# A decoder layer on one core: the head of its attention and the border to its output projection in another order

## The chip, the core and the metric

The kernel runs on one core of one Trainium2 chip. The metric is the device time of one execution in microseconds. Three runs of the kernel before took 1400.11, 1399.2 and 1398.51 us; their median is 1399.2.

## The reference

One inference step of a hybrid decoder layer, for a prompt of 1,024 positions and for 8 samples of 8 new positions each, whose past of 1,024 positions lies in a paged cache (pages of 128 positions, found over a page table). The width is 1,024.

```
xn = rmsnorm(x); z = xn @ w_in            # columns: q, k, v of 4 heads, then u, va
s_m = q_m . k_m / 8 + bias(distance)      # m = 0, 1: two score maps per head, causal
a = softmax(s_0) - lambda * softmax(s_1)
o = rmsnorm_per_head(a @ v) * (1 - 0.2)
g = u * (tril(W) layernorm(va) + b)       # in chunks of 128 positions
x = x + rmsnorm(concat(o, g) @ w_out)
x = x + rmsnorm(convffn(rmsnorm(x)))      # w_up, causal conv of width 3, silu gate, w_down
```

## The kernel before

TensorE does all products. The large weights and their inputs are split into a high and a low part, so a projection consists of three products (high by high, high by low, low by high) that are summed in a bank of PSUM.

**Input projection.** 90 jobs (list at L410 to 426) run in the order va, u, k with the gates, q with the key rows, v. A job has 24 matmuls (L1936) into bank n % 8 (L429), and ScalarE or VectorE takes the bank when it is done. The last 18 jobs make the values, the last nine of them those of heads 2 and 3; the very last makes the samples' rows.

**Attention.** 32 steps, one for each of four heads and eight blocks of 128 queries. Block b sees b + 1 blocks of keys, so a step is one to eight blocks wide; the last head goes from wide to narrow (L451). A step i is: scores for both maps (TensorE, `scores`, banks 0 and 1 for the first, 2 and 3 for the second map); the row maxima with the bias added (VectorE, `near_max`, and in steps wider than one bank `far_max` for the rest); two exponentials (ScalarE, `exponent`, into prob0 and prob1); the mix of the two maps by lambda (VectorE, `mix`); the transposition of the mix (TensorE, `turn`); its copy out of PSUM (ScalarE, `take_turned`); the product with the values (TensorE, `weigh`); a square for the norm (ScalarE, `out_square`), the factors (GpSimd, L1279 to 1286) and the normed output (VectorE, `out_norm`). The scores of step i wait for both exponentials of step i - 1, since all steps use the same banks.

Between these, the samples' attention runs in pieces: a key page is transposed (`turn_key`), copied to kt by ScalarE (even pages) or VectorE (odd ones) (`take_keys`), and multiplied by the samples' queries (`smp_scores`); `own_scores` takes the new positions' own keys. The transposes of keys, of mixes and of outputs share two banks, 4 and 5, in turn (`ring`). GpSimd copies the gated part into `res` (L1277) after the last job.

**Output projection.** Nine tiles of rows (L2151). A tile multiplies eight slices k of 128 inputs by w_out; each slice takes six matmuls (L2147). Rows of w_out are loaded as wo_raw[k] and split into wo_hi (ScalarE, `split_w_out`) and wo_lo (VectorE). The tile's input is split in the same way: `split_ahead` copies res to act_lo, `split_rest` makes the low part, `split_place` the high one. The first tile takes the slices in the order 5, 4, 3, 2, 1, 6, 7, 0 (`FIRST_K`), after all turns and weighings of attention; the samples' last turn stands ahead of slice 0.

**What sets the order.** Each engine works off its own queue in order, and the order is written out by hand: ScalarE's from L1026, VectorE's from L1610, TensorE's from L2094. Loads and stores stand on the sync engine's queue from L758: key unit 0, the stores of the values, key unit 1, then units of four key pages and sample values of eight pages in turns, w_out and the gains. Engines wait for each other by counting semaphores. Memory is laid out by hand too: res lies where the high part of the input is, kt, prob0 and the second key buffer where its low part is (L237 to 242), and so can be written only once the jobs are done with them; two slices of w_out (6 and 7) take the place of the bias.

## Time and profile before

| what | value |
|---|---|
| median of three runs | 1399.2 us |
| profiled execution, its own time | 1397.16 us |
| its span in the trace | 1395.4 us |
| granted TensorE clock, mean | 0.995 |
| TensorE busy | 1362.7 us, 98% of the span |
| TensorE weight loads (beside it) | 1224.6 us, 88% |
| VectorE busy | 701.6 us, 50% |
| ScalarE busy | 465.0 us, 33% |
| GpSimd busy | 166.0 us, 12% |
| chain that ended last | TensorE 91%, VectorE 2%, ScalarE 2%, issue 2%, queues and DMA 2% |

The profiled execution is the one that the trace shows. Its time is the span and 1.76 us around it. Busy shares are means over all stages, and the stages have different limits: what an edit is worth is read from the stage that it stands in. In the rows below a time is in microseconds from the start of the span. In a timeline, a row is a run of equal instructions: start, busy time, engine, line, operation, output and inputs, their shape, the count, and in brackets the idle time of the engine ahead of it and what ended that. The granted clock of 1.00 is 2.4 GHz, 0.50 is 1.2 GHz.

### The profile page before, as it was taken

The numbers are of one execution on the slowest core, as the hardware profiler recorded it, in microseconds if no ns is written. First come the engines' busy times: TensorE is split into PE (matmuls) and PEld (weight loads), VectorE is DVE, ScalarE is ACT, GpSimd is POOL, SyncE is SP. The second block draws the span as 40 slices with busy tenths as digits, with TensorE's granted clock in tenths as the row PEclk, the third lists the DMA queues.
The fourth block names the chain that finished last, engine by engine and source line by source line (L and its number), as shares of the span: only waits on it lengthen the run. The fifth ranks groups of instructions, "written<-read, shape, count | busy, mean of one in ns | idle before, by whom it ended". The sixth has DMA issues, their size and how long they took to land.

```text
span 1395.4 us, 22368 instructions
## 1 busy us (share of the span) xinstructions
PE 1362.7 (98%) x8646; PEld 1224.6 (88%) x8646; DVE 701.6 (50%) x1168; ACT 465.0 (33%) x780; POOL 166.0 (12%) x322
## 2 busy tenths in 40 slices
PE   7999999979999899999999999999999999999997
PEld 6999999956667688899898989898989899999986
DVE  6333422166868655454546363645454536354555
ACT  5421021045757544343131323132323232232332
POOL 2254000022222121120000000000000000000003
PEclk9999999999999999999999999999999999999999
DMA  7102023165664623132011111111020202011117
GB/s 263 62 31 65 31 76 98 53 181 169 208 189 175 197 90 121 68 114 69 23 61 30 60 30 60 30 47 43 21 69 15 75 15 75 15 60 30 46 31 132
DMA packets 93289, 112.65 MB, mean 81 GB/s; under 512 B 6428, under 2 KB 65221, under 8 KB 93221
## 3 DMA queue, kind: packets, MB, share of 16 engines
q1 hardware_dynamic: 89845, 103.60, 23.2%
q0 software_dynamic: 1136, 4.06, 1.7%
q10 hardware_dynamic: 2240, 4.06, 0.8%
q8 instruction: 44, 0.72, 0.2%
q14 instruction: 24, 0.20, 0.0%
HBM read 96.76 MB, written 14.69 MB: 80 GB/s over the span
## 4 chain that ended last, share of the span: by engine, by line
PE 91%; DVE 2%; issue 2%; ACT 2%; SPq 1%; DMA 1%; POOL 1%; ACTq 0%; DVEq 0%; POOLq 0%
PE PS L2192 37%; PE PS L1936 17%; PE PS L2256 16%; PE PS L2147 7%; PE PS L2017 2%; PE PS L1992 2%; PE PS L2271 2%; PE PS L2286 2%; PE PS L2040 2%; PE PS L2086 1%; PE PS L2063 1%; PE PS L1922 1%; PE PS L2007 1%; PE PS L2139 1%; PE PS L2071 1%
## 5 line engine op out<-in xcount | busy, mean ns | idle before, releaser
L2192 PE MATMUL PS<-act_lo,wu_hi 128*128 128x364 f32 (+1 forms) x1056 | 346.4, 328 | 0.0
L2192 PE MATMUL PS<-act_hi,wu_hi 128*128 128x364 f32 (+1 forms) x1056 | 346.0, 328 | 0.2 <-DVE wu_lo L1747 0.2
L2192 PE MATMUL PS<-act_hi,wu_lo 128*128 128x364 f32 (+1 forms) x1056 | 346.0, 328 | 0.0
L2192 PEld LDWEIGHTS PS<-act_hi,wu_hi 128*128 128x128 f32 x1056 | 198.6, 188 | 1.0 <-DVE wu_lo L1747 0.5
L2192 PEld LDWEIGHTS PS<-act_lo,wu_hi 128*128 128x128 f32 x1056 | 198.1, 188 | 0.4
L2192 PEld LDWEIGHTS PS<-act_hi,wu_lo 128*128 128x128 f32 x1056 | 198.4, 188 | 0.0
L1733 DVE TENSOR_TENSOR y_acc<-y_acc,PS 128x512 f32<-128x512 f32 x162 | 111.1, 686 | 116.1 <-PE PS L2256 116.1
L2256 PE MATMUL PS<-wd_hi,g_hi 128*128 128x512 f32 x324 | 130.1, 401 | 0.0
L2256 PE MATMUL PS<-wd_lo,g_hi 128*128 128x512 f32 x324 | 128.0, 395 | 0.0
L2256 PE MATMUL PS<-wd_hi,g_lo 128*128 128x512 f32 x288 | 114.0, 396 | 0.0
L1154 ACT CAST g_hi<-conv 128x1088 fp32r<-128x1088 f32 x21 | 23.2, 1105 | 245.6 <-PE PS L2256 189.6
L1756 DVE SCALAR_TENSOR_TENSOR conv<-h_gate,cwi,conv 128x1023 f32<-128x1023 f32 x22 | 28.3, 1284 | 140.7 <-ACT conv L1142 140.7
L1325 POOL COPY stT<-hsw 128x32 f32 (+1 forms) x22 | 12.6, 572 | 700.4 <-DVE conv L1767 658.5
L1936 PE MATMUL PS<-act_hi,w_hi 128*128 128x364 f32 (+1 forms) x288 | 95.8, 333 | 0.0
L1936 PE MATMUL PS<-act_lo,w_hi 128*128 128x364 f32 (+1 forms) x288 | 94.4, 328 | 0.0
L1936 PE MATMUL PS<-act_hi,w_lo 128*128 128x364 f32 (+1 forms) x288 | 94.4, 328 | 0.0
L1936 PE MATMUL PS<-w_hi,act_hi 128*128 128x256 f32 x288 | 82.8, 288 | 2.3 <-DVE act_lo L1384 2.3
L1936 PE MATMUL PS<-w_hi,act_lo 128*128 128x256 f32 x288 | 81.8, 284 | 0.0
L1936 PE MATMUL PS<-w_lo,act_hi 128*128 128x256 f32 x288 | 81.3, 282 | 0.0
L2256 PEld LDWEIGHTS PS<-wd_hi,g_hi 128*128 128x128 f32 x324 | 60.8, 188 | 21.4 <-DVE y_acc L1733 8.2
L2256 PEld LDWEIGHTS PS<-wd_lo,g_hi 128*128 128x128 f32 x324 | 60.9, 188 | 12.3
L1756 DVE SCALAR_TENSOR_TENSOR conv<-h_up,cwi,conv 128x1023 f32<-128x1023 f32 x21 | 26.9, 1281 | 86.1 <-ACT conv L1142 86.1
(268 smaller groups left out, 2383.5 us busy)
## 6 DMA issues: line engine op xcount, KB each, us to landing
wu_raw<-in_w_up_dram SPq DMA_DIRECT2D x44, 512.0 KB, 3.8
kpage<-in_cache_k_dram SPq DMA_DIRECT2D x64, 256.0 KB, 2.9
vpage<-in_cache_v_dram SPq DMA_DIRECT2D x64, 256.0 KB, 3.0
wd_raw<-in_w_down_dram SPq DMA_DIRECT2D x22, 512.0 KB, 5.3
w_raw<-in_w_in_dram SPq DMA_DIRECT2D x20, 512.0 KB, 4.7
wo_raw<-in_w_out_dram SPq DMA_DIRECT2D x8, 512.0 KB, 5.5
x_res<-in_x_prompt_dram SPq DMA_DIRECT2D x8, 512.0 KB, 4.2
out_dram<-x_mid SPq DMA_DIRECT2D x8, 512.0 KB, 2.9
```

Source lines behind the costliest of these rows:

```text
L1154: nc.scalar.copy(g2_hi[e][:, NS:] if last else g_hi[:, e, NS:], conv[:, 1, :]).then_inc(g_hi_ready, 1)
L1733: nc.vector.tensor_tensor(dst, dst, PS[:, 6 + half, :], ALU.add).then_inc(ybank_free, 1)
L1756: nc.vector.scalar_tensor_tensor(conv[:, half, NS + 1:], h[:, NS:NTOK - 1], w1, conv[:, half, NS + 1:], ALU.mult, ALU.add).then_inc(tap1_r ...
L1936: mm = nc.tensor.matmul(out, lhs, rhs, start=(i == 0), stop=(i == len(pairs) - 1))
L1992: mm = nc.tensor.matmul(score_cols(i, m)[:, c:e], qT[d, h, qs], kT[d, h, NS + c:NS + e], start=True, stop=True)
L2017: mm = nc.tensor.matmul(PS[:, out_bank(i), 0:DV], at_sb[:, i % 2, P * k:P * k + P], v_all[:, k, DV * h:DV * h + DV], start=(k == 0), stop= ...
L2040: mm = nc.tensor.transpose(PS[:, ring_bank("key", n), P * h:P * h + P], kpage[u % 2][:, p, P * h:P * h + P], ident[:])
L2147: mm = nc.tensor.matmul(PS[:, Y_BANK[t % 2] + half, :], a[:, k, wide(TILES[t])], w[:, 512 * half:512 * half + 512], start=(first and j == ...
L2192: mm = nc.tensor.matmul(PS[:, 3 * half + c, 0:kept(c)], a[:, half, k, :], b[:, k, KEPT[c]], start=(j == 0), stop=(j == len(parts) - 1))
L2256: mm = nc.tensor.matmul(PS[:, 6 + half, :], g, w[:, e, 512 * half:512 * half + 512], start=(j == 0), stop=(j == len(parts) - 1))
L2271: nc.tensor.matmul(PS[:, LAST_BANK[t % 4] + half, :], g, w[:, e, 512 * half:512 * half + 512], start=(j == 0), stop=False)
L2286: mm = nc.tensor.matmul(PS[:, LAST_BANK[t % 4] + half, :], g, w[:, 512 * half:512 * half + 512], start=False, stop=(e == 1 and j == len(pa ...
```

## The change

At the head of attention:

- The last nine value jobs begin with the samples' rows instead of ending with them, and the last four jobs use only banks 6 and 7. TensorE makes the scores of steps 0 and 1 ahead of the last job.
- VectorE makes lambda, places the samples' queries and takes the maxima of steps 0 and 1 before it takes the last job (`ahead`). ScalarE's exponential for lambda comes after the q jobs, not after the va jobs.
- ScalarE goes to the exponentials of step 0 as soon as the last job is done; the wait for the stores of the values stands at the first split of w_out, in step 28.
- The own scores move from step 1 to step 0 and into bank 6, their exponential from step 2 to step 1. Key pages 0 and 1 are transposed in step 0, 2 and 3 in step 1, 4 to 7 in step 2 (before: 0 to 3 in step 0, then two a step).
- Steps 1, 3, 11 and 19 use the second bank of each map. For a step whose bank the step before did not use (2, 3, 4, 12, 20, and the steps with a second bank), VectorE takes a first maximum, or both far maxima, ahead of the mix of the step before (`early`).
- Key unit 1 has a buffer of its own, `kpage1_first`, in the space of the second sample value buffer, and is loaded before the values are stored. Value load 1 waits for eight key transposes. GpSimd's copies into res wait for six maxima.

At the border:

- ScalarE and VectorE split slices 3, 5 and 4 of w_out in steps 28 and 29, and slice 2 in step 30.
- Slices 6 and 7 are loaded into space of the queries and keys, ahead of the last value load and after all scores; the gains go where these slices were.
- The first tile's input is split in three pieces (slices 4 and 5, 0 to 3, 6 and 7) instead of two.
- The tile's products stand between the last turns and weighings: slice 5, turn 30 and weigh 29, slice 4, turn 31, slice 3, weigh 30, slices 2, 1 and 6, weigh 31, slice 7, the samples' turn, slice 0. The two last turns go to banks 1 and 0.

The diff, cut to its core (VectorE's functions move up in the text unchanged, but for the bank of the own scores):

```diff
         if kind in ("va", "v"):
-            jobs += [(kind, g, half, 0, s) for s in range(STEPS)]
+            order = range(STEPS) if (kind, half) != ("v", 1) else [STEPS - 1, *range(STEPS - 1)]
+            jobs += [(kind, g, half, 0, s) for s in order]
...
-    bank_of = [4 + n % 4 if n < STEPS else n % 8 for n in range(len(jobs))]
+    bank_of = [4 + n % 4 if n < STEPS else n % 8 if n < len(jobs) - 4 else 6 + n % 2 for n in range(len(jobs))]
...
+    def second_bank(i):
+        return i in (1, 3, QB + 3, 2 * QB + 3)
...
+    def early(i):
+        return last_user(i, 1 if second_bank(i) else 0) < i - 1
...
-        return P if width(i) == 5 else 0
+        return P if width(i) == 5 else 512 if second_bank(i) else 0
...
-        return range(4) if i == 0 else range(2 * i + 2, min(2 * i + 4, 4 * 2 * NB))
+        return range(2 * i, 2 * i + 2) if i < 2 else range(4, 8) if i == 2 else range(2 * i + 2, min(2 * i + 4, 4 * 2 * NB))
...
-    WO_SPLIT = [3, 2, 5, 4, 1, 6, 7, 0]
+    WO_SPLIT = [3, 5, 4, 2, 1, 6, 7, 0]
     FIRST_K = [5, 4, 3, 2, 1, 6, 7, 0]
+    PIECES = [slice(4, 6), slice(0, 4), slice(6, KD)]
+    PIECE_OF = [1, 1, 1, 1, 0, 0, 2, 2]
...
             elif b == 0:
                 sp.wait_ge(gated_kept, AG)
+            else:
+                sp.wait_ge(kturn_ready, 8)
...
         load_keys(0)
+        sp.wait_ge(job_ready, first_of[len(GROUPS) - 1])
+        load_keys(1)
...
-        load_keys(1)
         for pr in range(NB // 2 - 1):
...
+        sp.wait_ge(score_ready, 2 * NSTEP)
+        load_w_out(range(6, KD))
         load_values(NB - 1)
         sp.wait_ge(nmax_ready, 2 * NSTEP)
-        load_w_out(range(6, KD))
...
         for n in range(STEPS - 3, STEPS):
             take_job(n)
-        act.wait_ge(lam_step, 3)
-        nc.scalar.activation(lam_exp, lam_sum, ACT.Exp).then_inc(lam_exp_ready, 1)
...
+        act.wait_ge(lam_step, 3)
+        nc.scalar.activation(lam_exp, lam_sum, ACT.Exp).then_inc(lam_exp_ready, 1)
...
-        def split_ahead(t, ks=slice(0, KD)):
-            if t == 0:
+        def split_ahead(t, piece=0):
+            if t == 0 and piece == 0:
+                act.wait_ge(gated_kept, AG)
+                act.wait_ge(kturn_ready, 4 * 2 * NB - 1)
+                act.wait_ge(turn_ready, turns_before(NSTEP - 3))
+            if t == 0 and piece == 1:
                 act.wait_ge(sscore_ready, 4 * NB)
-                act.wait_ge(gated_kept, AG)
-            if t == 0 and ks.start == 0:
+                act.wait_ge(ot_taken, NSTEP // OB - 1)
+            if t == 0 and piece == 2:
+                act.wait_ge(turn_ready, turns_before(NSTEP - 2))
+                act.wait_ge(sat_ready, 2 * (NB // 2 - 1))
...
+            if k == WO_SPLIT[0]:
+                act.wait_ge(rows_stored, 16 * STEPS)
...
-        act.wait_ge(rows_stored, 16 * STEPS)
-        act.wait_ge(dve_took, n_dve)
-        for i in range(2):
-            act.wait_ge(krow_stored[i], 16 * ((STEPS + 1 - i) // 2))
+        act.wait_ge(job_ready, len(jobs))
+        exponent(0, 0)
+        exponent(0, 1)
         for i in range(NSTEP):
             if i >= 3:
                 out_square(i - 3)
             if i >= 2:
                 take_turned(i - 2)
+            if i == NSTEP - 3:
+                split_w_out(4)
+            if i == NSTEP - 2:
+                split_w_out(2)
+            if i == NSTEP - 1:
+                split_place(0, 0)
...
                     take_keys(n)
-            exponent(i, 0)
-            exponent(i, 1)
-            if i == 2:
+            if i >= 1:
+                exponent(i, 0)
+                if i == NSTEP - 1:
+                    split_ahead(0, 1)
+                exponent(i, 1)
+            if i == 1:
                 own_exponent()
             if i in SMP_STEP:
                 smp_take(SMP_STEP.index(i))
...
-            if i == 29:
+            if i == NSTEP - 4:
                 split_w_out(3)
-            if i == 30:
-                split_w_out(2)
+                split_w_out(5)
+            if i == NSTEP - 2:
+                split_ahead(0, 0)
+        split_ahead(0, 2)
+        take_turned(NSTEP - 2)
+        split_place(0, 1)
+        split_w_out(1)
         out_square(NSTEP - 3)
-        take_turned(NSTEP - 2)
-        split_ahead(0, slice(4, KD))
-        split_w_out(5)
-        take_turned(NSTEP - 1)
-        split_place(0, slice(4, KD))
-        split_ahead(0, slice(0, 4))
-        split_w_out(4)
-        out_square(NSTEP - 2)
-        split_place(0, slice(0, 4))
-        split_w_out(1)
         smp_exponent(NB // 2 - 1, 1)
         part_exponent(NB // 2 - 1)
         split_w_out(6)
+        split_place(0, 2)
+        take_turned(NSTEP - 1)
         split_w_out(7)
+        out_square(NSTEP - 2)
         out_square(NSTEP - 1)
         split_w_out(0)
+        split_ahead(1)
+        split_place(1)
...
-        split_ahead(1)
         take_out(NSTEP // OB - 1)
-        split_place(1)
         split_ahead(2)
...
         pool.wait_ge(job_ready, len(jobs))
+        pool.wait_ge(nmax_ready, 2 * 3)
...
+        def ahead():
+            dve.wait_ge(lam_exp_ready, 1)
+            nc.vector.tensor_scalar(lam_dif, lam_exp[:, 1:2], LAM_INIT, None, ALU.subtract).then_inc(lam_step, 1)
+            dve.wait_ge(lam_step, 4)
+            nc.vector.tensor_tensor(neg_lam, lam_dif, lam_exp[:, 0:1], ALU.subtract).then_inc(lam_ready, 1)
+            place_queries()
+            dve.wait_ge(sel_loaded, 32)
+            dve.wait_ge(lam_ready, 1)
+            nc.vector.scalar_tensor_tensor(row_coef, select_sb[:, 65:66], neg_lam, select_sb[:, 64:65],
+                                           ALU.mult, ALU.add).then_inc(rowcoef_step, 1)
+            nc.vector.tensor_scalar(gain_col, gain_col, 1.0 - LAM_INIT, None, ALU.mult).then_inc(rowcoef_step, 1)
+            dve.wait_ge(bias_loaded, 16)
+            dve.wait_ge(bias_zero, 1)
+            for i in range(2):
+                for m in range(2):
+                    near_max(i, m)
         for n, (kind, g, half, f, c) in enumerate(jobs):
             if g > split - 1 and g + 1 < len(GROUPS) and g + 1 > split:
...
+            if n == len(jobs) - 1:
+                ahead()
...
+            if i >= 2 and early(i):
+                if wide_step(i):
+                    far_max(i, 0)
+                    far_max(i, 1)
+                else:
+                    near_max(i, 0)
             if i >= 1:
                 mix(i - 1)
             if i in ZERO_STEP and i >= 28:
                 zero_values()
-            if i == 2:
-                dve.wait_ge(bias_zero, 1)
+            if i == NSTEP - 3:
+                split_w_out(3)
+                split_w_out(5)
+                split_w_out(4)
             for m in range(2):
-                if wide_step(i):
+                if wide_step(i) and not early(i):
...
-                near_max(i, m)
+                if i >= 2 and (wide_step(i) or not early(i) or m == 1):
+                    near_max(i, m)
...
-            if i == 30:
-                split_w_out(3)
+            if i == NSTEP - 2:
+                split_rest(0, 0)
+                split_w_out(2)
+        smp_softmax(NB // 2 - 1, 1)
+        split_rest(0, 1)
+        split_rest(0, 2)
         mix(NSTEP - 1)
         zero_values()
-        split_rest(0, slice(4, KD))
-        split_w_out(2)
-        split_w_out(5)
-        split_rest(0, slice(0, 4))
-        out_norm(NSTEP - 3)
-        smp_softmax(NB // 2 - 1, 1)
-        split_w_out(4)
         split_w_out(1)
-        out_norm(NSTEP - 2)
         smp_factors(NB // 2 - 1)
         split_w_out(6)
+        out_norm(NSTEP - 3)
         split_w_out(7)
-        out_norm(NSTEP - 1)
+        out_norm(NSTEP - 2)
         split_w_out(0)
         split_rest(1)
+        out_norm(NSTEP - 1)
+        take_rows(NB // 2 - 1)
         split_rest(2)
-        take_rows(NB // 2 - 1)
...
-            if i == 4:
-                pe.wait_ge(own_biased, NB // 2)
-            if i in (QB + 4, 2 * QB + 4):
+            if i in (QB + 3, 2 * QB + 3):
                 pe.wait_ge(sat_taken, 2 * (i // QB))
                 pe.wait_ge(orows_ready, i // QB)
...
+            for j, (c, e) in enumerate(parts):
+                user = last_user(i, 1 if second_bank(i) else j)
+                if user >= 0:
+                    pe.wait_ge(prob_ready, 2 * user + 2)
                 for m in range(2):
...
+        for n in range(STEPS, len(jobs)):
+            if n == STEPS + 1:
+                pe.wait_ge(ws_taken, 2)
+            if n == len(jobs) - 1:
+                for b in range(4):
+                    pe.wait_ge(*bank_last[b])
+                scores(0)
+                scores(1)
+            project(n)
...
         def weigh(i):
             h, n = i // QB, width(i)
             pe.wait_ge(at_taken, turns_before(i + 1))
+            if i == 0:
+                pe.wait_ge(own_biased, NB // 2)
             if 1 <= i < NSTEP - 2:
...
         for i in range(NSTEP):
-            scores(i)
+            if i >= 2:
+                scores(i)
...
+            if i == 0:
+                pe.wait_ge(v_kept, 2)
+                pe.wait_ge(*bank_last[OWN_BANK])
+                own_scores()
+                pe.wait_ge(*bank_last[SMP_BANK])
             if i == 1:
-                pe.wait_ge(v_kept, 2)
-                own_scores()
                 smp_scores(0)
             if i >= 1:
                 smp_scores(i)
-            if i >= 2:
-                weigh(i - 2)
-            if i >= 1:
-                turn(i - 1)
+            if i < NSTEP - 1:
+                if i >= 2:
+                    weigh(i - 2)
+                if i >= 1:
+                    turn(i - 1)
             if i in SMP_STEP:
...
-        turn(NSTEP - 1)
-        weigh(NSTEP - 2)
-        weigh(NSTEP - 1)
...
                     pe.wait_ge(wo_lo_ready, WO_SPLIT.index(k) + 1)
-                    pe.wait_ge(act_ready, 1 if j < 2 else 2)
+                    pe.wait_ge(act_ready, ready_split(0, PIECE_OF[k]))
+                if t == 0 and j == 0:
+                    pe.wait_ge(ot_taken, NSTEP // OB - 1)
+                    pe.wait_ge(at_taken, turns_before(NSTEP - 2))
+                if t == 0 and j == 1:
+                    turn(NSTEP - 2)
+                    weigh(NSTEP - 3)
+                if t == 0 and j == 2:
+                    turn(NSTEP - 1)
+                if t == 0 and j == 3:
+                    weigh(NSTEP - 2)
+                if t == 0 and j == KD - 2:
+                    weigh(NSTEP - 1)
```

## Rows read from the trace of the kernel before

**Rows 1.** Windows by stage: window, length, busy (count) PE PEld DVE ACT POOL, clock, DMA share, GB/s.

```profile
284.00:453.00 169.00, 155.65 (x1470) 107.14 (x1468) 123.34 (x345) 105.02 (x280) 36.66 (x81) 0.98 0.60 189
453.00:495.00 42.00, 37.70 (x461) 28.12 (x459) 24.29 (x55) 25.16 (x56) 7.12 (x19) 0.96 0.55 177
495.00:600.00 105.00, 105.00 (x511) 87.56 (x510) 57.12 (x61) 40.12 (x66) 17.38 (x38) 1.00 0.26 90
```

**Rows 2.** TensorE's timeline, head: start, length, what, [idle before <-releaser].

```profile
283.36 0.49 PE L1992 MATMUL PS<-kT,qT 64*128 64x128 f32 x4 [0.60 <-DVE v_all L1472]
...
286.24 1.09 PE L2040 MATMUL PS<-ident,kpage 128*128 128x128 f32 x8 [1.37 <-ACT kt L929]
...
289.70 1.23 PE L1992 MATMUL PS<-kT,qT 64*128 64x256 f32 x4 [2.36 <-ACT prob L939]
...
291.56 1.97 PE L2040 MATMUL PS<-ident,kpage 128*128 128x128 f32 x8 [0.63 <-DMA kpage<-in_cache_k_dram]
...
297.25 1.09 PE L2040 MATMUL PS<-ident,kpage 128*128 128x128 f32 x8
...
310.61 1.56 PE L1992 MATMUL PS<-kT,qT 64*128 64x512 f32 x8 [1.05 <-ACT prob L939]
```

**Rows 3.** Windows of 2 us, one in the head and one at the border.

```profile
290.00:292.00 2.00, 1.37 (x6) 0.65 (x5) 1.32 (x6) 0.00 (x0) 0.00 (x0) 0.50 0.75 241
...
474.00:476.00 2.00, 1.99 (x5) 1.00 (x3) 1.85 (x4) 2.00 (x5) 0.57 (x2) 0.50 0.76 249
```

**Rows 4.** ScalarE's timeline, head.

```profile
285.60 0.59 ACT L929 COPY kt<-PS 128x512 f32<-128x512 f32 x1 [51.02 <-DMA out_dram<-v_all]
...
287.54 1.28 ACT L939 ACT_TABLE_LOAD   x1
```

**Rows 5.** TensorE's timeline, border.

```profile
467.83 0.91 PE L2017 MATMUL PS<-v_all,at_sb 128*128 128x128 f32 x6 [0.81 <-DVE o_nrm L1511]
...
473.06 0.80 PE L2147 MATMUL PS<-wo_hi,act_hi 128*128 128x512 f32 x1 [1.40 <-DVE wo_lo L1608]
...
476.25 0.51 PE L2147 MATMUL PS<-wo_hi,act_hi 128*128 128x512 f32 x1 [0.26 <-DVE wo_lo L1608]
...
485.43 2.00 PE L2071 MATMUL PS<-c_mat,s_prob 128*128 128x64 f32 x16 [0.54 <-DVE wo_lo L1608]
...
494.04 0.50 PE L2147 MATMUL PS<-wo_hi,act_hi 128*128 128x512 f32 x1
```

**Rows 6.** Chain of waits, second output tile: start, length, what.

```profile
494.11 22.48 PE PS L2147 x96
```

**Rows 7.** VectorE's timeline, four places.

```profile
257.81 0.29 DVE L1475 COPY v_smp<-v_all 64x256 f32<-64x256 f32 x1
...
279.98 0.42 DVE L1472 COPY v_all<-PS 128x256 f32<-128x256 f32 x1 [2.40 <-PE PS L1936]
...
283.25 0.81 DVE L1475 COPY v_smp<-v_all 64x256 f32<-64x256 f32 x1
...
355.08 0.55 DVE L1480 TENSOR_REDUCE far_min<-PS 128x1 f32<-128x384 f32 x1
...
484.16 1.22 DVE L1608 TENSOR_TENSOR wo_lo<-wo_raw,wo_hi 128x1024 fp32r<-128x1024 f32 x1
```

**Rows 8.** GpSimd's timeline, head.

```profile
282.83 4.26 POOL L1277 COPY res<-uT 128x1088 f32<-128x1088 f32 x4 [58.74 <-PE PS L1936]
```

**Rows 9.** TensorE's timeline, step 13.

```profile
357.30 1.56 PE L1992 MATMUL PS<-kT,qT 64*128 64x512 f32 x8 [0.88 <-ACT prob L939]
```

**Rows 10.** ScalarE's timeline, border.

```profile
479.46 2.00 ACT L1024 CAST wo_hi<-wo_raw 128x1024 fp32r<-128x1024 f32 x2 [3.39 <-DMA wo_raw<-in_w_out_dram]
481.37 0.33 ACT L955 ACTIVATE PS<-PS,small 128x128 f32<-128x128 f32 x1
```

**Rows 11.** Sync queue's timeline, border.

```profile
456.20 17.29 SPq L752 DMA_DIRECT2D vpage<-in_cache_v_dram  x16
473.53 0.91 SPq L756 DMA_DIRECT2D wo_raw<-in_w_out_dram  x2
```

167 lines of the change are left out of this document (78 added, 89 removed).

## The prediction

> **What bounds the kernel now.** I read the table of engines by stage first. From 495 us on TensorE is busy all the time, and between 284 and 495 us, in attention and at the border to the output projection, it is not: 13.35 us idle of 169 and 4.30 of 42 [rows 1]. The change touches these two stages alone, and what follows them is TensorE's own work, so whatever the first output tile wins is still won at the end.
>
> Next I read TensorE's timeline for the idle time ahead of each instruction. From the end of the last projection job (about 282.76 us) to the scores of step 5 at 310.61 there are nine such stretches, 7.58 us together; the first, the last and the three largest stand in [rows 2]. The causes: the copy of the last values (0.60), key pages that ScalarE took late (1.37), the first exponentials (2.36), a key page from DRAM (0.63), the exponentials of step 4 (1.05). The stretch is also partly run at the lower clock: granted 0.50 from 290 to 292 us, which is 1.2 GHz of 2.4 [rows 3], after TensorE had waited. Eight key transposes take 1.97 us there and 1.09 later [rows 2]: 0.88 lost. The scores of step 1 (1.23 us) lose half, 0.6, and I add 0.1 for the own scores behind them: 1.6. ScalarE explains both large waits: it sat until 285.60 behind the stores of the values, then loaded a function table for 1.28 us [rows 4].
>
> At the border, from the scores of step 31 at 465.37 to the second output tile at 494.04, there are six stretches, 4.31 us together, the first 0.81 at 467.83, the last 0.54 at 485.43 [rows 5]. Again the clock fell, to 0.50 at 474 to 476 us [rows 3]: the first six products run from 473.06 to 475.99 (476.25 less 0.26), 2.93 us [rows 5], where six cost 1.40 at full clock (22.48 us for 96, [rows 6]): 1.5 lost.
>
> **The head, part by part.** TensorE's own work from 282.76 to 310.61 is 27.85 - 7.58 - 1.6 = 18.67 us. None of it is dropped: the scores of steps 0 and 1 move ahead of the last job, four key transposes move from step 0 to step 1 and from step 1 to step 2.
> - The two early scores cost nothing: about 1.05 us of the 18.67, paid before the last job instead of after it. Their banks 0 to 3 must be free, and with the last four jobs on banks 6 and 7 they have been for several jobs; a job lasts 2.82 us (the copy of its values is 0.42 long, with 2.40 idle ahead of it, [rows 7]).
> - The last job covers VectorE's new prelude (lambda, placing the queries, four maxima): some ten small instructions and the maxima over 128 and 256 columns fit the 2.82 us and the 1.05 of the scores, so that the first exponential waits only for the job. If they took longer, I would put it at the last two maxima, 0.8 us.
> - ScalarE no longer waits for the value stores there (that wait now stands in step 28, long after), and the table load goes to where ScalarE idles ahead of the last group. The 1.37 and 2.36 go.
> - Key unit 1 is issued before the value stores. On the sync queue it delays the first store by well under a microsecond; its reader comes long after. The 0.63 goes. A second buffer makes this safe.
> - The second value load now waits for the eighth key transpose, the GpSimd copies for the sixth maximum. Behind the copies stand the first square's factors and, through them, value load 0 on the sync queue and the key loads behind it; those are issued no later than now (value load 0 stands behind key loads there too), the factors have no cover (below).
>
> What is late next: the new order leaves one wait in each of four steps. Step 1: the second sample score needs a key copy that VectorE makes only after the own scores' softmax and a mix. Step 2: the seventh and eighth key transposes need buffers freed behind two maxima and a mix. Step 3: the weighing needs step 0's norm, which waits for GpSimd, whose four copies take 4.26 us [rows 8] and now start only after step 2's maxima. Step 5: the exponentials of step 4, as before. The trace has none of the first three. Their bounds are 0 (all covered) and the old 7.58; I take the nearest row, the wait that a step of this kind shows, 1.05 [rows 2], four times, and 0.4 for the small ones: 4.6. So step 5 starts at 279.94 + 2.82 + 18.67 + 4.6 = 306.0 instead of 310.6: **4.6 us gained**, between 0 and 9.2.
>
> Here a rule is to be weighed. The row: VectorE's copy of the sample values takes 0.29 us by itself and 0.81 while GpSimd copies [rows 7, 8], so it was held for 0.5. The Trainium skill (SBUF — State Buffer, Who interferes with whom) says that the two share a port, and that a VectorE instruction with two SBUF inputs is held, whole, by a GpSimd one that reads SBUF. That speaks against moving the copies from a quiet time into steps 2 and 3, where the mix has two SBUF inputs: by the rule up to one copy, 1.1 us, would be lost, a head of 3.5. I keep 4.6, since the copies start behind step 1's mix and last about until step 2's; 3.5 goes into the range.
>
> **Steps 11 and 19** use the second bank pair, and in steps 12 and 20 both far maxima precede the mix. The scores there already start without a wait; what can go is the wait at the next step's scores (0.88 at 357.30, and the same in the next head, [rows 9]), since one far maximum of 0.55 [rows 7] leaves the path. Twice that, less 0.3 for the later mix: **0.8**, between 0 and 1.8.
>
> **The border.** TensorE's work from 465.37 to 494.04 is 28.67 - 4.31 - 1.5 = 22.86 us, and stays. Products of the first tile now stand between the turns and weighings of steps 29 to 31.
> - The splits of w_out slices 3, 5, 4 move to steps 28 and 29: per slice 1.0 us on ScalarE [rows 10] and 1.22 on VectorE [rows 7]. VectorE has nearly five idle microseconds ahead of step 29's maxima and ScalarE three; cost nothing there, 0.3 if they slip. Slice 2 stands ahead of step 30's exponentials: 0.4 later, hidden by the tile's first products (1.4 each).
> - Slices 6 and 7 are loaded before value load 7 instead of after it. The queue issued sixteen value pages in 17.29 us and the two slices only at 473.53 [rows 11], and ScalarE then idled 3.39 us for them [rows 10]. Now they go at about 466, when all scores are done. Queued behind that new wait are value load 7 and the gains; load 7 ends 2 us later, at 475.5, and is read 10 us after that.
> - New waits: the tile's start on its bank's last copies (0.25), the turn of step 31, since a split of 1.22 stands ahead of step 30's mix now and a third of it is covered (0.8), and the last slice. For that one the weighing of step 31 comes just before the seventh slice's products; then follow a square of 0.33 [rows 10] (0.5 with the hand-over), the slice's split on ScalarE (1.0) and on VectorE (1.22), 2.7 us, against 1.4 of products: 1.3. Together 2.4.
>
> Gain 4.31 + 1.5 - 2.4 = 3.4; following the steps one after another gave 4.1; I take **3.6**, between 0 (all idle time comes back) and 5.8 (none).
>
> **Sum.** 4.6 + 0.8 + 3.6 = 9.0 us. The profiled execution took 1397.16 us (span 1395.4), so 1388.2; the median of the three runs, 1399.2, is 2.0 above it, so **1390.2**.
>
> **Rivals.**
> - *All covered*: no new wait shows. 1399.2 - 9.2 - 1.8 - 5.8 = 1382.4. For it: in attention VectorE idles for 27% and ScalarE for 38% of the time [rows 1]. Against: queues are in order, and three of the four waits in the head are chains over three engines.
> - *One half only*: the chain over ScalarE, VectorE and GpSimd sets the pace at one place. 1393.8 without the border, 1394.8 without the head. For it: every wait there ends on another engine.
> - *The change doesn't do what it says*: ahead of the last job only scores and maxima run, since the probabilities lie in space that this job still reads; the waits return one step later and the clock falls with them. 1399.2 - 0.8 = 1398.4. Against: the largest wait had causes that are really removed [rows 4].
> - *Slower: the lower clock over the whole new head.* 18.67 - 1.05 = 17.6 us of work after the last job would double: + 17.6, of which 4.6 hide in the idle time: 1390.2 + 13 = 1403.2. It decides once more than 9 us of that work run at 1.2 GHz. For it: at 290 to 292 us the granted clock is 0.50, and the new head begins with the same key transposes. The Trainium skill (TensorE: Matmul & The Clock Gate, Part 4: PE-mode transpose) says that transposes do not bring the full clock; by that rule the head could stay slow. Against: in the trace the low clock followed idle time, and it rose again over key transposes and own scores.
>
> **Chances.** Forecast (1386.5 to 1394) 0.58, all covered 0.13, one half 0.13, not what it says 0.09, slower 0.05 for the clock and 0.02 for what I don't see. A measurement of this kernel can tell some 0.2% (2.8 us) from no change: faster 0.84, same 0.09, slower 0.07. The range leaves out the last two cases and a little of the best: 1384.5 to 1396.5.
>
> **What would show it.** Right: no table load after the last job; step 5's scores 22 us after the end of the last job instead of 27.9; granted clock 1.0 throughout; the second tile 25 us after step 31's scores instead of 28.7, with ScalarE not waiting for slices 6 and 7. Wrong: a granted clock under 1 behind the last job, a wait of over 2 us in steps 1 to 3 that ends on GpSimd or VectorE, or one for slice 0.

## The result and the profile after

The changed kernel took 1389.09 us (median of 4 runs, 1388.19 to 1389.97), the one before 1399.26 us (4 runs). The ratio is 0.9927, with a 95% interval of 0.991 to 0.9944: 10.2 us faster, where 1390.2 had been forecast. In a second measurement (experiment 10) the changed kernel took 1388.85 against 1399.33 (ratio 0.9932, 0.992 to 0.9944).

The profiled execution took 1389.97 us. The page's table of engines, and the windows by stage that answer to [rows 1]:

```profile
span 1388.2 us, 22368 instructions
...
PE 1360.4 (98%) x8646; PEld 1222.2 (88%) x8646; DVE 700.8 (50%) x1169; ACT 460.8 (33%) x780; POOL 169.9 (12%) x322
...
284.00:450.00 166.00, 154.97 (x1512) 106.40 (x1514) 123.07 (x333) 106.14 (x284) 39.64 (x83) 1.00 0.61 187
450.00:490.00 40.00, 38.31 (x435) 28.88 (x427) 22.09 (x55) 22.57 (x53) 9.63 (x19) 0.96 0.60 191
490.00:600.00 110.00, 110.00 (x548) 92.77 (x547) 59.99 (x68) 40.08 (x68) 22.67 (x39) 1.00 0.30 95
```

TensorE's idle time went from 13.35 to 11.03 us in attention and from 4.30 to 1.69 at the border, and the granted clock in attention from 0.98 to 1.00. To see where the span's 7.2 us came from, I cut it at four marks that both traces have. A time in brackets is that of a second profile of the changed kernel, of experiment 10:

| stretch | before | after | difference |
|---|---|---|---|
| end of the last job but one to step 5's scores | 30.67 | 24.92 (25.34) | -5.75 (-5.33) |
| step 5's scores to step 31's scores | 154.76 | 155.95 (155.99) | +1.19 (+1.23) |
| step 31's scores to the second output tile | 28.67 | 25.30 (23.76) | -3.37 (-4.91) |
| the rest: ahead of the head, behind the border | 1181.3 | 1182.0 (1182.0) | +0.7 (+0.7) |

The first mark is, before the change, the end of that job's last product, and after it the start of the early scores. Counted from the start of the last product in both, the head's difference is -5.82 (-5.40) and the rest's +0.8. The rest's difference says little: over the changed kernel and its edits below it varies from 1180.8 to 1183.0.

So the head gained more than forecast, the steps between lost where a gain was forecast, and the border lies on either side of the forecast, by execution.

**The head.** TensorE's timeline in place of [rows 2], from the early scores on:

```profile
280.18 0.93 PE L2044 MATMUL PS<-kT,qT 64*128 64x128 f32 x8
...
284.95 1.10 PE L2114 MATMUL PS<-sk,qp 128*32 128x64 f32 x64
...
288.65 0.64 PE L2128 MATMUL PS<-kt,qp 128*32 128x256 f32 x8 [1.01 <-DVE kt L1516]
...
291.66 0.66 PE L2105 MATMUL PS<-ident,kpage_first 128*128 128x128 f32 x4 [0.24 <-ACT kt L959]
292.99 0.66 PE L2105 MATMUL PS<-ident,kpage_first 128*128 128x128 f32 x4 [0.67 <-DVE kt L1516]
...
298.44 0.68 PE L2082 MATMUL PS<-v_all,at_sb 128*128 128x128 f32 x4 [0.94 <-DVE o_nrm L1507]
...
301.68 0.66 PE L2105 MATMUL PS<-ident,kpage 128*128 128x128 f32 x4 [0.37 <-ACT at_sb L979]
...
305.10 1.56 PE L2044 MATMUL PS<-kT,qT 64*128 64x512 f32 x8 [0.72 <-ACT prob L969]
```

The brackets are to be read as a list of what is late now: the copy of key 3 in step 1, the buffers of keys 6 and 7 in step 2, the first norm in step 3, and in step 4 a copy of a turned mix (0.37) and the exponentials. That makes 3.95 us in place of 7.58. Where eight key transposes stand together they take 1.0 to 1.1 us: the clock no longer falls. The own scores (1.10 us here) had run at the low clock before, and taken 1.90:

```profile
293.45 1.90 PE L2049 MATMUL PS<-sk,qp 128*32 128x64 f32 x64
```

ScalarE starts step 0's first exponential 0.2 us after TensorE's first work behind the last job (283.99), with no table load in between:

```profile
284.19 0.37 ACT L969 ACTIVATE prob<-PS,small 128x128 f32<-128x128 f32 x1 [47.78 <-PE PS L1996]
```

**The steps.** In step 12, and in the same way in step 20, two waits stand where [rows 9] had one (the norm's is new), 1.17 us instead of 0.88. From step 12's scores to step 13's it takes 5.72 us instead of 5.12; the other half of the 0.6 is in eight key transposes, 1.37 us instead of 1.09. VectorE's timeline in step 12, first of the kernel before, then of the changed one, and TensorE's transposes and two waits of the changed one:

```profile
352.39 0.75 DVE L1504 SCALAR_TENSOR_TENSOR prob<-prob,small,prob 128x512 f32<-128x512 f32 x1
353.12 0.56 DVE L1480 TENSOR_REDUCE far_min<-PS 128x1 f32<-128x384 f32 x1
```

```profile
347.61 1.02 DVE L1476 TENSOR_REDUCE far_min<-PS 128x1 f32<-128x384 f32 x2 [0.54 <-PE PS L2044]
...
349.00 0.75 DVE L1500 SCALAR_TENSOR_TENSOR prob<-prob,small,prob 128x512 f32<-128x512 f32 x1
...
347.94 1.37 PE L2105 MATMUL PS<-ident,kpage 128*128 128x128 f32 x8
...
350.33 0.91 PE L2082 MATMUL PS<-v_all,at_sb 128*128 128x128 f32 x6 [0.45 <-DVE o_nrm L1507]
...
352.39 1.56 PE L2044 MATMUL PS<-kT,qT 64*128 64x512 f32 x8 [0.72 <-ACT prob L969]
```

Step 12's scores start at 352.18 before and at 346.67 after. Before, the mix of step 11 ran while VectorE waited for them: it started 0.2 us after they did. Now two far maxima wait for the scores, with 0.54 us of idle time, and the mix starts 2.3 us after them; norm, maxima and exponentials follow it. The longer transposes have a like cause one step earlier: the fifth waits for ScalarE's copy of the turned mix of step 10 (at 348.12). That copy stands in ScalarE's queue behind step 11's second exponential, and VectorE makes the maximum for it later than before, behind the mix of step 10.

**The border.** TensorE's timeline in place of [rows 5], the clock behind its one long wait, and the sync queue in place of [rows 11]:

```profile
461.05 0.49 PE L2044 MATMUL PS<-kT,qT 64*128 64x128 f32 x4
...
463.01 0.47 PE L2214 MATMUL PS<-wo_hi,act_hi 128*128 128x512 f32 x1 [0.31 <-ACT res L993]
...
476.20 2.00 PE L2136 MATMUL PS<-c_mat,s_prob 128*128 128x64 f32 x16 [1.37 <-DVE wo_lo L1604]
...
486.35 0.50 PE L2214 MATMUL PS<-wo_hi,act_hi 128*128 128x512 f32 x1
```

```profile
480.00:482.00 2.00, 2.00 (x15) 1.32 (x16) 0.00 (x0) 0.09 (x1) 0.00 (x0) 0.50 0.04 8
```

```profile
461.61 0.81 SPq L785 DMA_DIRECT2D wo_raw<-in_w_out_dram  x2
463.19 8.41 SPq L781 DMA_DIRECT2D vpage<-in_cache_v_dram  x8
```

The tile starts 2.0 us after the scores of step 31, and of six waits two are left: 0.31 at its start (0.46 in the second profile), 1.37 for the last slice. Slices 6 and 7 are issued 0.6 us after the last scores, and ScalarE has no wait on a load here any more. The last wait was followed by a granted clock of 0.50. That is what parts the two profiles: up to the samples' turn both take 15.15 us, from there 10.15 with the low clock and 8.61 without it.

### The profile page after: what moved, and what is told of

Read it like the earlier page. It is cut to its first block, busy times and chain, and to the rows that moved or that the text cites. A ratio compares the mean times of both kernels' runs of the same rounds, so it can differ in the third digit from the quotient of the medians.

```text
span 1388.2 us, 22368 instructions
## 1 busy us (share of the span) xinstructions
PE 1360.4 (98%) x8646; PEld 1222.2 (88%) x8646; DVE 700.8 (50%) x1169; ACT 460.8 (33%) x780; POOL 169.9 (12%) x322
## 4 chain that ended last, share of the span: by engine, by line
PE 92%; DVE 2%; issue 2%; ACT 1%; POOL 1%; DMA 1%; SPq 0%; ACTq 0%; DVEq 0%; POOLq 0%
PE PS L2271 37%; PE PS L1996 17%; PE PS L2335 16%; PE PS L2214 7%; PE PS L2082 2%; PE PS L2044 2%; PE PS L2350 2%; PE PS L2365 2%; PE PS L2105 2%; PE PS L2151 1%; PE PS L2128 1%; PE PS L2070 1%; PE PS L1982 1%; PE PS L2206 1%; DMA x_in<-in_x_prompt_dram 1%
```

## The experiments

Twelve runs follow, eleven of edited kernels and one of the changed kernel again. "25.34" below is always the first stretch of the table (end of the last job but one to step 5's scores), by which the heads are compared: six of the edited kernels, and the changed one in its second profile, have 25.34 or 25.35.

**1. The head and the steps alone.** The whole border is set back: slices' order, splits, the place of the products, the order of the loads of slices 6 and 7, but not their place in memory (core of the edit):

```diff
-        sp.wait_ge(score_ready, 2 * NSTEP)
-        load_w_out(range(6, KD))
         load_values(NB - 1)
         sp.wait_ge(nmax_ready, 2 * NSTEP)
+        load_w_out(range(6, KD))
...
+        turn(NSTEP - 1)
+        weigh(NSTEP - 2)
+        weigh(NSTEP - 1)
```

> The change without its border: the head of attention and the steps as changed, the output projection's first tile after the last weighings as before. My theory, by the two traces: the head gains 5.75 us (step 5's scores start 24.9 us after the end of the last job but one instead of 30.7), steps 12 and 20 give back 0.6 each, and the border gains the rest by itself, 3.4 us. Then this kernel is 4.5 us faster than the one before, about 1394.7, and its stretch from step 31's scores to the second tile is again 28.7 us with a granted clock of 0.50 at its start. Rival, the two halves aren't independent (the border's idle time came from a late head, or the head's gain is lost again at the old border, where loads of w_out slices 6 and 7 set the end): the border stretch grows beyond 30 us and the kernel is 0 to 2 us faster than before.

Measured: 1396.7 us (10 runs, 1393.97 to 1398.45) against 1400.03, ratio 0.9978 (0.9968 to 0.9987): 3.3 us, between my theory (4.5) and the rival (0 to 2). The head came as in the changed kernel (25.34), the steps lost their 1.2, but the border took 32.79 us instead of 28.67. TensorE, ScalarE and the sync queue show why:

```profile
480.84 0.51 PE L2202 MATMUL PS<-wo_hi,act_hi 128*128 128x512 f32 x1 [3.04 <-DVE wo_lo L1592]
...
478.48 1.99 ACT L1056 CAST wo_hi<-wo_raw 128x1024 fp32r<-128x1024 f32 x2 [6.74 <-DMA wo_raw<-in_w_out_dram]
...
451.86 19.49 SPq L781 DMA_DIRECT2D vpage<-in_cache_v_dram  x16
471.39 0.91 SPq L785 DMA_DIRECT2D wo_raw<-in_w_out_dram  x2
```

The sixteen value pages start 4.3 us earlier than in [rows 11], but end only 2.1 us earlier. Behind them come the slices, which ScalarE could split at 478.48, 1.0 us earlier than in [rows 10]. The head's gain ran into a transfer whose end does not move with it. TensorE's six waits at the border are 6.8 us instead of 4.3; the rest of the longer border goes with a second stretch at a low clock, behind the wait of 3.04 (0.56 from 482 to 484 us). In this execution nothing of the gain was left; the median kept 3.3. Why the sixteen loads took 19.5 us here and 17.3 before stays open.

**2. Slices 6 and 7 loaded late.** Of the whole change only this order is set back (the first five lines of the diff above).

> The changed kernel with the loads of w_out slices 6 and 7 back behind value load 7. My theory, from the run without the border: the queue is busy with sixteen value pages until about 471 us however early attention ends, the slices land at about 477 to 478, and the first tile, which now reaches slice 6 at 472, waits for them: 5 to 8 us of idle time ahead of slice 6, and a low clock behind it. The kernel is 5 to 9 us slower than the changed one, 1394 to 1398: most of what head and border gain together. Rival: the slices' loads share the DMA engines with the value pages in either order, and only 2 to 3 us are lost.

Measured: 1398.57 us (10 runs) against 1398.85, ratio 0.9999 (0.9989 to 1.0009). One swap in a queue takes the whole gain away, and 0.6 us more than the far end of my expectation. TensorE, ScalarE and the clock:

```profile
479.98 0.80 PE L2214 MATMUL PS<-wo_hi,act_hi 128*128 128x512 f32 x1 [7.51 <-DVE wo_lo L1604]
...
477.62 1.04 ACT L1062 CAST wo_hi<-wo_raw 128x1024 fp32r<-128x1024 f32 x1 [8.45 <-DMA wo_raw<-in_w_out_dram]
...
480.00:482.00 2.00, 2.00 (x5) 1.61 (x6) 1.34 (x2) 0.44 (x3) 1.39 (x2) 0.50 0.02 8
```

The earlier the tile gets to slice 6, the longer it waits for it. In the three kernels with the old order of loads ScalarE gets the slices between 477.6 and 479.5 us, whether the last scores are at 465.4 or at 461.0 to 461.7. The reverse, the two loads moved alone in the kernel before, was not run.

**3. Steps 11 and 19 on the first banks.**

```diff
-        return i in (1, 3, QB + 3, 2 * QB + 3)
+        return i in (1, 3)
```

> The changed kernel with steps 11 and 19 back on the first banks (steps 1 and 3 keep the second). My theory: in steps 12 and 20 both far maxima stand ahead of the mix of the step before and wait for their scores, so the mix, which ran in that wait before, runs behind it; that costs 0.6 us in each. Taken away, the scores of step 13 start 0.6 earlier and those of step 21 another 0.6: 1.2 us faster than the changed kernel. Rival, as the prediction had it: the second bank gains 0.4 in each of the two steps, and without it the kernel is 0.8 us slower than the changed one.

Measured: 1387.62 us, ratio to the kernel before 0.9913 (0.9897 to 0.993). From step 5's to step 31's scores it takes 154.75 us, as before the change (154.76), and 1.24 less than the second profile of the changed kernel. The wait is that of [rows 9] again:

```profile
353.18 1.56 PE L2044 MATMUL PS<-kT,qT 64*128 64x512 f32 x8 [0.88 <-ACT prob L969]
```

The second bank in these steps is a loss of 0.6 us each, as the reading of VectorE's timeline had it, and not a gain.

**4. The wait for slice 0 behind the samples' turn.** The turn does not read the slice, but TensorE waited for the slice ahead of it.

```diff
+                if t == 0 and j < KD - 1:
+                    pe.wait_ge(wo_lo_ready, WO_SPLIT.index(k) + 1)
                 if t == 0:
-                    pe.wait_ge(wo_lo_ready, WO_SPLIT.index(k) + 1)
...
                     smp_turn(NB // 2 - 1)
+                    pe.wait_ge(wo_lo_ready, WO_SPLIT.index(k) + 1)
                 mm = out_products(t, k, j == 0, j == KD - 1)
```

> The changed kernel with one wait moved: TensorE waits for the low part of slice 0 behind the samples' turn instead of ahead of it (the turn doesn't read it). My theory: the 1.37 us that TensorE idles at 474.83 are this wait alone, and the low clock at 478 to 482 us, which follows it, is its consequence. Then the idle time goes (the turn takes 2.3 us, the slice is ready 1.4 us after its start), the granted clock stays 1.00, six products take 1.4 us instead of 2.4, and the kernel is about 3 us faster than the profiled execution of the changed kernel and 1.4 to 3 faster than its median. Rival: the turn has to wait for the norm of step 30 or another late result as well, and the idle time stays above 1 us with the low clock behind it: no change.

Measured: 1388.02 us, ratio 0.9921 (0.9905 to 0.9938). The bracket ahead of the turn is gone:

```profile
475.44 1.90 PE L2136 MATMUL PS<-c_mat,s_prob 128*128 128x64 f32 x16
```

Step 31's scores to the second tile: 22.34 us, 1.42 less than the second profile (23.76) and 2.96 less than the first profile (25.30). The medians alone would not have shown it: 1388.02 lies 0.8 below 1388.85, taken on another chip, and the runs overlap.

**5. GpSimd's copies at the end of the last job.**

```diff
         pool.wait_ge(job_ready, len(jobs))
-        pool.wait_ge(nmax_ready, 2 * 3)
```

> The changed kernel without GpSimd's wait for six maxima: its four copies start at the end of the last job, 8 us earlier, and run beside the own softmax and the mix of step 0. Theory one, by the Trainium skill's rule on the shared port (SBUF, who interferes with whom): the mix of step 0, whose two inputs lie in SBUF, is held until a copy of 1.05 us ends; it then takes up to 1.4 us instead of 0.35, the second sample score waits up to 2 us instead of 1.0, and the head is 0 to 1 us slower. Theory two, no holding: the mix takes 0.35, and the weighing of step 1, which waits 0.94 us for the first norm behind the copies, no longer waits; the head is up to 0.9 us faster.

Measured (one profile): 1389.28 us; the head takes 25.42. VectorE and GpSimd:

```profile
287.78 1.12 DVE L1496 SCALAR_TENSOR_TENSOR small<-small 128x1 f32<-128x1 f32 x1
...
284.69 4.20 POOL L1321 COPY res<-uT 128x1088 f32<-128x1088 f32 x4 [59.81 <-PE PS L1995]
```

Both theories were half right. Not the mix was held, but the small instruction ahead of it, which multiplies columns of one number per partition: 1.12 us instead of 0.22, ending at 288.90, with the last copy. The second sample score then waits 1.91 us instead of 1.0. Against that the weighing of step 1 waits 0.54 instead of 1.36. The sum is zero. The Trainium skill (SBUF — State Buffer, Who interferes with whom) says that a VectorE instruction with two SBUF inputs is held as a whole by a GpSimd one that reads SBUF: this trace agrees (0.9 us), and it holds for an instruction of one column, too. In the changed kernel the copies run from 292.52 to 296.72, between two mixes, and hold nothing.

**6. The scores of steps 0 and 1 behind the last job.**

```diff
-                scores(0)
-                scores(1)
             project(n)
+            if n == len(jobs) - 1:
+                scores(0)
+                scores(1)
```

> The changed kernel with the scores of steps 0 and 1 behind the last job instead of ahead of it. My theory: what the scores' place buys is that maxima and exponentials of step 0 are ready when the last job ends. Behind it, VectorE's prelude waits for the scores, ScalarE's first exponential comes 1.5 to 2 us later, and so do the mix of step 0, the copy of key 3 and the second sample score: the wait there grows from 1.0 to about 2.5 us, and step 5's scores start 1 to 2 us later, counted from the end of the last job but one (24.9 to 25.4 in the runs so far). Rival: the gain of the head came from ScalarE alone, freed from the stores and the table load; the old order had the scores there too; then nothing changes, within 0.3 us.

Measured (one profile): 1388.77 us, beside 1388.85 for the changed kernel on the same chip. The rival was right: nothing changes. ScalarE's first exponential and the first wait:

```profile
284.40 0.37 ACT L969 ACTIVATE prob<-PS,small 128x128 f32<-128x128 f32 x1 [47.72 <-DVE small L1485]
...
288.86 0.64 PE L2129 MATMUL PS<-kt,qp 128*32 128x256 f32 x8 [1.01 <-DVE kt L1516]
```

The first exponential has to wait for the last job in either order, since its output lies in space that the job reads. With the scores behind it, the exponential waits for a maximum instead, and starts 0.27 us after TensorE's first work of step 0 (284.13) where it was 0.20. The wait in step 1 is the same 1.01.

**7. ScalarE's wait for the stores of the values in its old place.**

```diff
         act.wait_ge(job_ready, len(jobs))
+        act.wait_ge(rows_stored, 16 * STEPS)
         exponent(0, 0)
```

> The changed kernel with ScalarE's wait for the stores of the values back in its old place, ahead of the first exponential. The last run left the place of the scores without effect, so the head's 5.3 us must have another cause. My theory: it is this wait (with the table load). The stores land about 2 us after the last job, so the first exponential comes at 286.5 instead of 284.2, and what hangs on it (mix of step 0, copy of key 3, second sample score) comes 2 us later: step 5's scores start 27 to 27.5 us after the end of the last job but one instead of 25.3. Rival: the wait is absorbed by the idle stretches that are left (4.4 us): under 0.5.

Measured (one profile): 1390.33 us; the head takes 27.57 instead of 25.34. ScalarE, TensorE and the clock:

```profile
286.39 0.37 ACT L969 ACTIVATE prob<-PS,small 128x128 f32<-128x128 f32 x1 [50.38 <-DMA out_dram<-v_all]
...
287.81 1.94 PE L2106 MATMUL PS<-ident,kpage 128*128 128x128 f32 x8 [2.16 <-ACT kt L959]
...
288.00:290.00 2.00, 2.00 (x12) 1.55 (x15) 0.25 (x2) 1.07 (x4) 0.00 (x0) 0.50 0.45 133
```

Both halves of the old picture come back, the idle time and the low clock behind it: 2.2 of the head's 5.3 us hang on this one wait.

**8. One more table load.**

```diff
         nc.scalar.activation(lam_exp, lam_sum, ACT.Exp).then_inc(lam_exp_ready, 1)
+        nc.scalar.activation(small[:, 244:246], lam_sum, ACT.Gelu_apprx_tanh)
```

> The changed kernel with one more small activation of the other function table behind lambda's exponential, so that the table has to be loaded again ahead of the first exponential of step 0 (its output is not used). My theory: the load of 1.28 us stands on the path then: the first exponential ends 1.3 us later, and step 5's scores start 26.3 to 26.6 us after the end of the last job but one instead of 25.3. Rival: the load is made while ScalarE waits for the last job, or is absorbed: no change.

Measured (one profile): 1388.94 us, the head 25.34. The load is there, but beside the last job:

```profile
283.04 1.28 ACT L970 ACT_TABLE_LOAD   x1 [44.60 <-DVE small L1486]
284.71 0.37 ACT L970 ACTIVATE prob<-PS,small 128x128 f32<-128x128 f32 x1 [0.38 <-PE PS L1997]
```

It starts when VectorE's maximum is there and ends 0.38 us before the job does. So the early scores may have a use: the maximum that they make early lets a load hide, which this kernel, with lambda's exponential moved, no longer has. That the load would show with the scores behind the job is argued only; it was not tried.

**9. The key transposes in their old places.**

```diff
-        return range(2 * i, 2 * i + 2) if i < 2 else range(4, 8) if i == 2 else range(2 * i + 2, ...
+        return range(4) if i == 0 else range(2 * i + 2, ...
```

> The changed kernel with the key transposes in their old places (keys 0 to 3 in step 0, then two a step). My theory: in the old order the third and fourth transposes need the two banks back, whose copies ScalarE makes behind the first exponentials; TensorE then waits 1 to 1.5 us in step 0, and step 2 gets shorter by its two waits (0.24 and 0.67). Net 0 to 1 us slower. Rival: keys 2 and 3 are copied earlier so, the wait at the second sample score (1.0) goes, and the head is up to 1 us faster.

Measured (one profile): 1389.69 us, the head 25.49. The waits move, and the end of the head hardly does (0.15 us):

```profile
284.74 1.09 PE L2105 MATMUL PS<-ident,kpage 128*128 128x128 f32 x8 [0.50 <-ACT kt L959]
...
298.23 0.68 PE L2082 MATMUL PS<-v_all,at_sb 128*128 128x128 f32 x4 [2.82 <-DVE o_nrm L1507]
```

In place of the waits of steps 1 and 2 (1.92 us) stand two, together 0.82, in steps 0 and 2, and the weighing of step 1 waits 2.82 instead of 1.36. That is the sign of one chain that sets the end of the head: what is won ahead of the first norm is lost in the wait for it.

**10. The changed kernel again.**

> The changed kernel itself once more, to stand beside the next two on the same chip. Theory one: the low clock behind the wait for slice 0 (478 to 482 us, 1.6 us lost) comes in some executions only, since two other kernels with the same 1.37 us of idle time kept 1.00 there; the runs then spread over some 2 us and the profile may show either. Theory two: it comes always, and the profile shows 0.50 behind that wait again. Median expected 1388.5 to 1390.

Measured: 1388.85 us (6 runs, five of them between 1388.31 and 1389.5, one at 1393.07). Theory one: the same idle time, and the clock stays up:

```profile
476.91 2.00 PE L2136 MATMUL PS<-c_mat,s_prob 128*128 128x64 f32 x16 [1.36 <-DVE wo_lo L1604]
...
480.00:482.00 2.00, 2.00 (x40) 1.65 (x42) 0.00 (x0) 0.76 (x2) 0.00 (x0) 1.00 0.13 47
```

Eight profiles have this wait, of 1.35 to 1.37 us. In six the clock behind it is 1.00 (this one and experiments 3 and 5 to 8), in two it is 0.50 for some microseconds (the first one and experiment 9). Neither of my theories had a cause for it. The first wait for a norm differs too, 1.36 against 0.94 in the first profile. GpSimd's power for the norm shows a cause, in the first profile and in experiment 3 (1.36, too):

```profile
297.07 0.56 POOL L1329 TENSOR_TENSOR small<-small 128x1 f32<-128x1 f32 x1
```

```profile
298.09 0.94 POOL L1329 TENSOR_TENSOR small<-small 128x1 f32<-128x1 f32 x1
```

VectorE's mix of step 2, with two inputs in SBUF, starts 0.03 us ahead of it in the first case and 0.11 in the second, and there GpSimd is the one that is held. In the second profile the mix is 0.11 ahead as well, and the power takes 0.94. The two meet within a tenth of a microsecond, and an execution falls on one side or the other; as the profile's times on GpSimd are rough, the order is argued, the 0.4 us is measured.

**11. Both edits, steps and wait.** The diffs of 3 and 4 together.

> The changed kernel with steps 11 and 19 back on the first banks and the wait for slice 0 behind the samples' turn. My theory: the two edits are in different places and add up: 1.2 us in the steps, 1.4 at the border, 2.6 us faster than the changed kernel, about 1386.5, and never a low clock at the border. Rival: the border takes up what the steps give, since loads of w_out or values are pinned to the queue; then it is 1.4 us faster at most.

Measured: 1385.59 us, ratio to the kernel before 0.9906 (0.9892 to 0.992), 3.3 below the changed kernel on the same chip. The stretches are 25.34, 154.75 and 22.35: they add up to the 2.65 us that experiments 3 and 4 showed by themselves. The medians differ by 0.6 us more than that; in the two profiles, 1.25 us more lie outside the three stretches, where no edit is.

**12. And the first norm.** With 11, step 3 is back on the first banks, and the copies are split:

```diff
-        return i in (1, 3)
+        return i in (1,)
...
         pool.wait_ge(job_ready, len(jobs))
-        pool.wait_ge(nmax_ready, 2 * 3)
         for g in range(AG):
+            if g == AG // 2:
+                pool.wait_ge(nmax_ready, 2 * 3)
             nc.gpsimd.tensor_copy(res[:, 4 + g, 0:NTOK], uT[:, g, :]).then_inc(gated_kept, 1)
```

> As the last one, and in the head: step 3 is back on the first banks too, and two of GpSimd's four copies run at the end of the last job, two behind the sixth maximum. My theory: the weighing of step 1 (waits of 0.94 to 1.36 us) hangs on the first norm, which stands on VectorE behind a maximum that waits for step 3's scores, and on GpSimd behind 4.2 us of copies. Both gone, the wait falls below 0.3, and the head is about 1 us shorter (24.0 us from the end of the last job but one to step 5's scores): 1385.5. Two copies at the start end at 286.3, ahead of VectorE's small instruction that one of four held for 0.9 us. Rival: step 3's scores, now in the bank that step 2's exponentials read, wait for them, and the wait only moves one instruction on: same time as the last one.

Measured: 1384.01 us (1383.55 to 1384.86), ratio 0.9891 (0.9876 to 0.9905): 15.3 us below the kernel before and 4.8 below the changed one on the same chip. GpSimd's copies, and TensorE at the end of the head:

```profile
283.67 2.12 POOL L1323 COPY res<-uT 128x1088 f32<-128x1088 f32 x2 [59.81 <-PE PS L1997]
291.90 2.13 POOL L1323 COPY res<-uT 128x1088 f32<-128x1088 f32 x2 [6.11 <-DVE small L1486]
```

```profile
303.43 1.56 PE L2045 MATMUL PS<-kT,qT 64*128 64x512 f32 x8 [1.05 <-ACT prob L969]
```

The head takes 23.79 us, 1.55 less; the weighing of step 1 waits no more, and step 5 has the 1.05 of [rows 2] again. Which of the two edits does it was not tried apart. The border of this profile takes 23.42 us, 1.07 more than in experiment 11, with an idle stretch of 0.71 that no other profile has there and for which the trace shows no releaser; its cause stays open:

```profile
481.28 0.39 PE L2156 MATMUL PS<-v_smp,s_own 64*8 64x128 f32 x4 [0.71 <-issue]
```

## Why the prediction was right, and where not

- **The head** (4.6 forecast, 5.3 to 5.75 measured). The four places of the new waits were right, each with the engine on which it ends; the 1.05 taken for each came out as 1.01, 0.91 (0.24 and 0.67), 0.94 to 1.36, and 0.72, so that the idle time was 3.95 and 4.37 us where 4.6 was put. More of the difference is in the work: 17.9 us instead of 18.67. The low clock had cost more than the 1.6 us of the sum, since the own scores, put at 0.1, had lost 0.8. The largest cause that the text named, ScalarE behind the stores, was shown by experiment 7. That the early scores "cost nothing" was right, but they bring nothing either (6), and neither does the order of the keys (9). What is left of the head's gain, some 3 us, is not split by the runs: the table load alone shows nothing (8), the key page from DRAM and the copy of the last values were not put back, and that such causes hide one behind the other is argued from experiments 6, 8 and 9.
- **GpSimd and VectorE.** The rule was weighed at 1.1 us and left out, since the copies would stand between two mixes. They do. Experiment 5 shows what they cost where they don't: 0.9 us on VectorE, which an earlier norm gave back.
- **The steps** (a gain of 0.8 forecast, a loss of 1.2 measured). The failed step is "one far maximum leaves the path ..., less 0.3 for the later mix". The maximum did leave it; but the mix had been covered by VectorE's wait for the scores, and behind two maxima that wait for the same scores it starts 2.1 us later. In steps 11 and 19 the mix was put behind a maximum as well, which delayed the key transposes of the next step by 0.3 us. The moved instruction was priced, its cover was not.
- **The border** (3.6 forecast; 3.4 and 4.9 in two profiles). The waits forecast were 0.25, 0.8 and 1.3; those measured 0.31 (0.46), none, and 1.37 (1.36). The work was some 0.9 us less than reckoned. The clock was taken as 1.00, and fell in two of the eight profiles that have this wait. A wait for slice 0 stood both in the sum and among the signs of an error, which was a slip of the text.
- **The rival "one half only"** was priced at 1393.8 without the border; experiment 1 gave 1396.7. The head's gain and the loads of slices 6 and 7 are not independent, and the prediction read the reordered loads by ScalarE's old 3.39 us of idle time, as a part of the border, and gave them no price of their own. Experiment 2 shows that the whole gain hangs on them: without them the rest of the change is worth nothing.
- **The clock rival** (the low clock over the whole new head) did not come: eight key transposes take 1.0 to 1.1 us in the head, and the granted clock of the stage is 1.00. In experiment 7 the clock was down to 0.50 at the key transposes behind the wait of 2.16 us and back at 1.00 from 292 us on, over eight key transposes and two sample scores. The Trainium skill (TensorE: Matmul & The Clock Gate, Part 4: PE-mode transpose) says that transposes do not bring the full clock; since other products always stood between them, no run here tests that rule by itself.
- **Profile and median.** The sum was made against one execution, 1397.16, and 2.0 was added for the median. The changed kernel's two profiled executions lie 0.9 above and 0.02 above their medians, so the 2.0 did not carry over. By the traces the gain was 7.2 and 8.3, not 9.0; by the medians 10.2 and 10.5. The hit owes something to luck: the gain put too high and the 2.0 added to it are errors of opposite sign. Kernels with the old order of loads spread over 4 to 5 us (before: 1396.7 to 1400.96 in 13 runs; experiment 2: 1397.11 to 1401.77), experiments 11 and 12 over 1.9 and 1.3. But the changed kernel itself spreads over 4.8 in the six runs of experiment 10, with one at 1393.07. Whether the landing of the slices makes the spread was not shown.

## What to carry to other kernels

Before pricing a gain at one place, follow it to the next transfer whose end does not move with it: a load that stands behind a long queue gives the gain back, and moving that load may be the whole change. When an instruction is put ahead of another on an engine, ask what the second was hidden behind; an idle wait that you pass is no longer its cover. And where a chain over three engines sets the end, single causes put back one by one show nothing: look for the wait that grows when another shrinks.

## What the runs showed of the hardware

- One idle stretch of 1.4 us on TensorE was followed by a granted clock of 0.50 in two profiles, and by 1.00 in six others at the same place. Where it fell, the way from there to the second tile took 1.5 us more.
- VectorE and GpSimd hold each other even over single columns: 0.22 us became 1.12 on VectorE (experiment 5), 0.56 became 0.94 on GpSimd (experiment 3).
- The load of a function table can run ahead of the last wait of the instruction that needs it: it began at 283.04, when VectorE's maximum was there, and the activation, which waited for TensorE too, at 284.71 (experiment 8).
